# First mixer of a two-block transformer kernel: index copies ahead of the gates' exponentials, score tiles scaled ahead of the states' scan

## The chip, the cores and the metric

One Trainium2 chip, one of its cores. The metric is the device time of one launch in microseconds, the median of several runs. The profile is that of one execution.

## The reference, cut to what matters

Three transformer layers in two blocks, on 512 tokens of width 1024, in float32. The change lies in the mixer of the first layer, which does two kinds of attention on one input projection:

```python
log_a = log_sigmoid(glow @ gate_up + gate_b) / 16        # the gates
o_gla = gla_chunked(gq, gk, gv, log_a)                   # chunks of 64, states by a scan
o_gla = rms_norm(o_gla, out_norm) * silu(gr)
q = rope(rms_norm(dq, q_norm)); k = rope(rms_norm(dk, k_norm))
iq, ik = rope(iq), rope(ik)                              # the index heads
score = sum over 8 heads of relu(iq . ik) * iw           # indexer
sel = top_k(causal score, 128)                           # each query keeps 128 keys
o_dsa = softmax(q . k over sel) @ v
mix = concat(o_gla, o_dsa) @ w_out
```

In `gla_chunked` the states follow state = decay * state + k^T v from chunk to chunk, and the decays are exponentials of cumulated gates.

## The kernel before, in words

Each engine has its own program, written out by hand, and the engines meet at semaphores. A program is strictly in order: an instruction that waits holds up all behind it. Three of them matter here, TensorE (`pe`), ScalarE (`act`) and VectorE (`dve`).

**Weights.** SyncE loads them into a ring of four slots (L1281) as TensorE empties them. GpSimd splits each slot into an upper and a lower float32r half (L1879, L1882), and TensorE forms each product from three matmuls of the halves (`products`, L393 to L395). So a projected tile of 128 features by 512 tokens takes 24 matmuls (`fm_tile`). Between its halves other small pieces of work are put in (`halfway`).

**PSUM banks.** `claim(b, name)` on TensorE waits until bank b has been drained of its last use; `ready` and `was_drained` wait for a bank's content and for its release. Bank 7 is shared, in turn, by all sums and swaps that are spoken of below.

**The index tiles** (t = 12, 8, 9, 10, 11). A tile is projected, ScalarE copies it to SBUF (`idx_copy`), TensorE multiplies the copy by a permutation into bank 7 (`idx_swap`, L839), and VectorE rotates it with the position tables (`idx_rotate`, L2223 to L2225), which frees bank 7. Between them VectorE works out differences of cumulated gates (`gla_diffs`), and ScalarE makes five exponentials of these for each of two halves (`gla_exps`). Then, over 24 steps m, come the index scores and 48 rounds of top-k on VectorE (`index_add`, L2279; `topk_rounds`, L2290 to L2293); the products of the index heads on TensorE (L863) wait for the adds.

**The late loop** has steps h = 0, 1, 2, ... On TensorE two steps go with one projected tile, so that the pieces of an even h stand ahead of it and those of an odd h in its middle. For the score tile x = 0 to 7 (queries and keys of the sparse attention):

- h = 2x+3: TensorE sums the squares into bank 7 (`column_sum`, L611), ScalarE makes the reciprocal root of it with a logarithm and an exponential (`qk_rstd`, into `rs`), VectorE scales the tile with it (`qk_scale`, L2394)
- h = 2x+4: TensorE permutes the scaled tile into bank 7 (`qk_swap`, L977)
- h = 2x+5: VectorE rotates it (`qk_rotate`, L2232 to L2234), which frees bank 7

At h = 3 and 5 the states are made (`states`, L916) and VectorE scans them (`kv_scan`, L2330, L2332). From h = 8 on 16 steps of sparse attention follow one another (scores L953, softmax on VectorE and ScalarE, transposes L961, outputs L969), at h = 9, 13, 17, 20 the masks of the gated attention (`gla_mask`). From h = 4 to 19 VectorE also does one unit of the conditioning product at each step (`rest_unit`, two instructions, L2043 to L2049), whose weights ScalarE's queue loads (`rest_load`).

Of the kernel before, what the change touches and what calls it, by code (L numbers as in the profile page):

```python
# [114 lines left out]
QK_TILES = [t for name, t in LATE_TILES if name == "qk"]  # L115
# [23 lines left out]
def build(nc, A, plan):  # L139

    ctx = ExitStack()
    with ctx:
# [5 lines left out]
        def sem(name):  # L148
            if name not in sems:
                sems[name] = ctx.enter_context(nc.semaphore(name))  # L150
            return sems[name]
# [69 lines left out]
        def V(name, i=0, n=1):  # L221
            a = _V[name][0] + i
            return vecs[:, a:a + n]
# [113 lines left out]
        def ready(eng, name, i=None):  # L337

            b, k = uses[name]
            if name in by_unit:  # L340
                read, n, step = by_unit[name]
                eng.wait_ge(read, n if i is None else i * step + n)
            else:
                eng.wait_ge(full[b], full_count[name])
            return b

        def was_drained(eng, name, i=None):

            b, k = uses[name]
            eng.wait_ge(drained[b], k + 1 if i is None else i + (k + 1))  # L350
# [907 lines left out]


        n_units = sum(c for _, _, c in units)  # L1260
        n_first = ADA_FIRST * ADA_UNITS
        n_ring = n_units - n_first - 1
# [28 lines left out]
        def _(act):  # L1291
# [8 lines left out]
            def f(out, in_, func, **kw):  # L1300
                return act.activation(out, in_, func, **kw)  # L1301
# [95 lines left out]
            def rest_load(n):  # L1397

                if n >= ADA_REST * ADA_UNITS:
                    return  # L1400
                if n >= 2:
                    act.wait_ge(sem(f"rest_read{n % 2}"), n // 2)
                act.dma_start(rest_w[n % 2][:, :, :], A["ada_rest"][n, :, :, :]).then_inc(sem(f"rest_filled{n % 2}"), 16)
# [39 lines left out]
            def idx_copy(n):  # L1443

                t = TURN_ORDER[n]
                b = ready(act, ("qk", t))
                f(L0["idx"][:, t - 8, :], ps[:, b, :], ACT.Copy).then_inc(sem("idx_copied"), 1)
# [13 lines left out]
            def gla_exps(p):  # L1461
                act.wait_ge(sem("gla_diffs"), p + 1)
                f(QD[:, p, :], G["gL"][:, p, :], ACT.Exp, scale=1.0 / 16.0)
                f(KD[:, p, :], KD[:, p, :], ACT.Exp, scale=1.0 / 16.0)
                f(G["gb"][:, p, :], G["eb"][:, p, :], ACT.Exp, scale=1.0 / 16.0)
                f(L0["dec"][:, p, :], G["gL"][:, p, GCH - 1:S:GCH], ACT.Exp, scale=1.0 / 16.0)
                f(G["eb"][:, p, :], G["eb"][:, p, :], ACT.Exp, scale=-1.0 / 16.0).then_inc(sem("gla_exps"), 1)
            rest_load(2)
            for n in range(2, 5):
                if n >= 3:  # L1470
                    gla_exps(n - 3)
                idx_copy(n)
                if n == 2:
                    rest_load(3)

# [425 lines left out]
        def _(dve):  # L1901
# [8 lines left out]
            def drain(ins, b):  # L1910
                return ins.then_inc(drained[b], 1)

            def drain_link(ins, name):

                drain(ins, uses[name][0])
                was_drained(dve, name)
# [299 lines left out]
            def rest_unit(n):  # L2216
                ada_unit("rest", n, 5 if n < 2 * ADA_UNITS else 1)
# [9 lines left out]
            def qk_rotate(x):  # L2227
                t = QK_TILES[x]
                v = L0["qk"][:, t, :]
                b = ready(dve, ("qk_swap", t))  # L2230
                swapped = ps[:, b, :]
                link(tt(v, v, tab("cos128"), ALU.mult))  # L2232
                link(tt(swapped, swapped, tab("sin128"), ALU.mult))
                drain(tt(v, v, swapped, ALU.add), b)  # L2234
# [90 lines left out]
            def kv_scan(p):  # L2325
                for n in range(NCH - 1):
                    b = ready(dve, ("kv", p, n % 2))
                    kv = ps[:, b, (n // 2) * P:(n // 2 + 1) * P]
                    if n == 0:
                        ins = dve.tensor_copy(G["st"][:, p, 1, :], kv)  # L2330
                    else:
                        ins = stt(G["st"][:, p, n + 1, :], G["st"][:, p, n, :], L0["dec"][:, p, n:n + 1], kv,  # L2332
                                  ALU.mult, ALU.add)
                    if n >= NCH - 3:
                        drain_link(ins, ("kv", p, n % 2))
                    else:
                        link(ins)

            def gla_mask(head):
                b = ready(dve, ("att", head))  # L2340
                if head:
                    ready(dve, ("go", head - 1))
                for i in range(NT):
                    ins = dve.copy_predicated(L0["att"][:, i, :], C("gla_mask").bitcast(I32), ps[:, b, i * P:(i + 1) * P])
                drain(ins, b)

            def gla_norm(head):
                dve.wait_ge(sem("go_rs"), head + 1)
                o = mixed(head)
                stt(o, o, V("gla_out"), rs[:, 1, :], ALU.mult, ALU.mult).then_inc(sem("gla_normed"), 1)  # L2350
# [16 lines left out]
            def mix_split(k):  # L2367
                hi, lo = mix_halves(k)
                link(dve.tensor_copy(hi, mixed(k)))
                tt(lo, mixed(k), hi.bitcast(F32), ALU.subtract).then_inc(sem("m0_split"), 1)  # L2370

            def dsa_front(n):
                i, hd = STEPS[n]
                w = (i + 1) * P
                b = ready(dve, ("dsa_s", n))
                if n >= 2:
                    ready(dve, ("dsa_pt", n - 2))
                drain_link(stt(T["P"][:, n % 2, 0:w], ps[:, b, 0:w], HEAD_SCALE, KEEP[i][:, 0:w],
                               ALU.mult, ALU.add), ("dsa_s", n))
                dve.tensor_reduce(L0["stat"][:, n % 2, 0:1], T["P"][:, n % 2, 0:w], AX, ALU.max, negate=True)\  # L2380
                    .then_inc(sem("dsa_max"), 1)

            def dsa_back(n):
                w = (STEPS[n][0] + 1) * P
                dve.wait_ge(sem("dsa_exp"), n + 1)
                link(dve.reciprocal(L0["stat"][:, n % 2, 2:3], L0["stat"][:, n % 2, 1:2]))
                ts(T["P"][:, n % 2, 0:w], T["P"][:, n % 2, 0:w], L0["stat"][:, n % 2, 2:3], None, ALU.mult)\
                    .then_inc(sem("dsa_probs"), 1)

            def qk_scale(x):  # L2390
                t = QK_TILES[x]
                dve.wait_ge(sem("qk_rs"), x + 1)
                b = uses[("qk", t)][0]
                drain(stt(L0["qk"][:, t, :], ps[:, b, :], V("dsa_q" if t < 4 else "dsa_k"), rs[:, 0, :], ALU.mult, ALU.mult), b)  # L2394
            for h in range(LATE_ENDS + 1):
                if h % 2 and 0 <= h // 2 - 2 < len(QK_TILES):
                    qk_rotate(h // 2 - 2)
                if 0 <= h - SCORES_AT - 1 < len(STEPS):
                    dsa_back(h - SCORES_AT - 1)
                if 0 <= h - SCORES_AT < len(STEPS):  # L2400
                    dsa_front(h - SCORES_AT)
                if h in KV_AT:
                    kv_scan(KV_AT.index(h))
                if h in ATT_AT:
                    gla_mask(ATT_AT.index(h))
                if h - 1 in GO_SUM_AT:
                    gla_norm(GO_SUM_AT.index(h - 1))
                if 2 * ADA_UNITS <= 2 * ADA_UNITS + h - REST_AT < ADA_REST * ADA_UNITS:
                    rest_unit(2 * ADA_UNITS + h - REST_AT)
                if h - OUTPUTS_AT >= NT and (h - OUTPUTS_AT) % NT == 0:  # L2410
                    was_drained(dve, ("dsa_o", h - OUTPUTS_AT - 1))
                    mix_split(GH + (h - OUTPUTS_AT) // NT - 1)
                t = h // 2 - 1 - len(QK_TILES)
                if 0 <= t < 4:
                    (gate_out if h % 2 else gate_sum)(t)
                if h in (21, 25):
                    for head in range((h - 21) // 2, (h - 21) // 2 + 2):
                        gla_out(head)
                if h % 2 and 0 <= h // 2 - 1 < len(QK_TILES):
                    qk_scale(h // 2 - 1)  # L2420

            was_drained(dve, ("ada", ADA_REST - 1))
            rest = mod[:, ADA_FIRST * NT:(ADA_FIRST + ADA_REST) * NT]
# [177 lines left out]
            for hd in range(RH):  # L2601
                for j in range(-1, NT):
                    n = 5 * hd + j + 1
# [130 lines left out]
            for half in range(2):  # L2734
                st = f"f2{half}"
                with dve.Fori(0, HALF2 // 4) as i:
                    for q in range(4):
                        hi, lo = (hid2[:, part, bass.ds(i * 4 + q, 1), :] for part in range(2))
                        n = i * 4 + (half * HALF2 + q + 1)
# [138 lines left out]
```

## Time and profile before

| | |
|---|---|
| median of 3 runs | 2552.91 us (2552.74 to 2553.02) |
| the profiled execution | 2548.31 us, of which the span is 2546.5 us |
| granted TensorE clock, mean | 0.994 |
| TensorE busy | 2480.3 us, 97% |
| VectorE busy | 1078.9 us, 42% |
| ScalarE busy | 447.5 us, 18% |
| GpSimd busy | 1687.1 us, 66% |

All times are on the clock of the profiled execution, from the start of its span. PE is TensorE, DVE VectorE, ACT ScalarE, POOL GpSimd. A line number is that of the kernel shown; L1301 is the helper that issues every ScalarE operation. In a timeline the bracket gives how long the engine stood idle ahead of an instruction, and what ended it. Instructions of one line in a row are merged (x2), and their durations overlap a little on TensorE, where matmuls are pipelined. PEclk is the granted clock of TensorE, 1.00 for 2.4 GHz and 0.50 for 1.2 GHz. The index tiles are treated from 54 to 90 us, the rounds go on to 188 us, and the late loop runs from about 177 to 312 us.

### The profile page before, as it was taken

To read this page: it belongs to the slowest core of one execution; us is meant where nothing else is said; L and a number is where in the kernel's file an instruction comes from. 1 tells how busy PE (TensorE), PEld (TensorE's weight loads), DVE (VectorE), ACT (ScalarE), POOL (GpSimd) and SP (SyncE) were. 2 spreads that over 40 slices of the span, in tenths; PEclk is the share of its full clock that TensorE was granted. 3 is DMA by queue.
4 is the path that set the end of the run, shared out by engine and by line. 5 is a ranking of instruction groups with operands and counts; after the bars stand their busy time and mean duration, and the time that the engine had idled before them with its cause. 6 is when DMAs were issued, how large, how long until landed. Compare 5 with 4: busy or idle time off the path is not lost.

```text
span 2546.5 us, 31351 instructions
## 1 busy us (share of the span) xinstructions
PE 2480.3 (97%) x11679; PEld 1989.7 (78%) x11679; DVE 1078.9 (42%) x1892; ACT 447.5 (18%) x884; POOL 1687.1 (66%) x789
## 2 busy tenths in 40 slices
PE   6999999999999989999999999999999999999998
PEld 3677778888887778888888768787887887888886
DVE  5898765444347444112140123205665244431322
ACT  4213520000012420000011011113443101100000
POOL 4564367777876357777887655675444887777774
PEclk9999999999999999999999999999999999999999
DMA  6323225555522122222333211221112222222222
GB/s 258 124 75 133 75 100 186 178 188 173 190 95 75 42 68 89 99 96 94 107 132 113 84 65 59 83 92 66 59 59 91 99 92 98 91 99 91 99 99 83
DMA packets 72840, 267.28 MB, mean 105 GB/s; under 512 B 8224, under 2 KB 8496, under 8 KB 72240
## 3 DMA queue, kind: packets, MB, share of 16 engines
q1 hardware_dynamic: 59760, 215.71, 25.1%
q10 hardware_dynamic: 12992, 50.34, 5.7%
q8 instruction: 63, 1.03, 0.2%
q14 instruction: 25, 0.20, 0.0%
HBM read 261.81 MB, written 4.19 MB: 104 GB/s over the span
## 4 chain that ended last, share of the span: by engine, by line
PE 86%; DVE 8%; issue 3%; ACT 1%; POOL 1%; DMA 1%; ACTq 0%; DVEq 0%; POOLq 0%; SPq 0%
PE ps L393 24%; PE ps L394 24%; PE ps L395 24%; PE ps L591 1%; PE ps L592 1%; PE ps L590 1%; DVE big L2291 1%; DVE big L2290 1%; PE ps L1088 1%; PE ps L438 1%; PE ps L1144 1%; PE ps L611 1%; PE ps L1169 1%; DVE big L2463 1%; PE ps L1058 1%
## 5 line engine op out<-in xcount | busy, mean ns | idle before, releaser
L1879 POOL TENSOR_TENSOR uppers<-ring,ones 128x1024 fp32r<-128x1024 f32 x389 | 740.5, 1904 | 779.9 <-DMA ring<-in_stream 776.4
L1882 POOL TENSOR_TENSOR lowers<-ring,uppers 128x1024 fp32r<-128x1024 f32 x389 | 939.9, 2416 | 30.4
L393 PE MATMUL ps<-x_hi,uppers 128*128 128x512 f32 x1120 | 450.2, 402 | 0.0
L395 PE MATMUL ps<-x_hi,lowers 128*128 128x512 f32 x1120 | 436.4, 390 | 0.0
L394 PE MATMUL ps<-x_lo,uppers 128*128 128x512 f32 x1120 | 436.1, 389 | 0.0
L393 PE MATMUL ps<-hid,uppers 128*128 128x512 f32 x736 | 290.1, 394 | 0.0
L393 PE MATMUL ps<-h_hi,uppers 128*128 128x264 f32 (+1 forms) x832 | 284.9, 342 | 4.2 <-DVE od_lo L2689 3.6
L395 PE MATMUL ps<-hid,lowers 128*128 128x512 f32 x736 | 286.7, 390 | 0.0
L394 PE MATMUL ps<-hid,uppers 128*128 128x512 f32 x736 | 286.4, 389 | 0.0
L394 PE MATMUL ps<-h_lo,uppers 128*128 128x264 f32 (+1 forms) x832 | 278.9, 335 | 0.0
L395 PE MATMUL ps<-h_hi,lowers 128*128 128x264 f32 (+1 forms) x832 | 278.1, 334 | 0.0
L393 PEld LDWEIGHTS ps<-x_hi,uppers 128*128 128x128 f32 x1120 | 210.4, 188 | 51.7 <-issue 9.6
L394 PEld LDWEIGHTS ps<-x_lo,uppers 128*128 128x128 f32 x1120 | 210.4, 188 | 48.7 <-issue 6.5
L395 PEld LDWEIGHTS ps<-x_hi,lowers 128*128 128x128 f32 x1120 | 210.2, 188 | 44.6
L1301 ACT ACTIVATE gate<-ps 128x512 f32<-128x512 f32 (+3 forms) x136 | 76.4, 562 | 850.8 <-PE ps L395 701.6
L393 PEld LDWEIGHTS ps<-h_hi,uppers 128*128 128x128 f32 x832 | 156.5, 188 | 32.0 <-issue 8.8
L394 PEld LDWEIGHTS ps<-h_lo,uppers 128*128 128x128 f32 x832 | 156.5, 188 | 17.5 <-issue 0.7
L395 PEld LDWEIGHTS ps<-h_hi,lowers 128*128 128x128 f32 x832 | 156.4, 188 | 16.4
L395 PEld LDWEIGHTS ps<-hid,lowers 128*128 128x128 f32 x736 | 138.1, 188 | 29.4
L394 PEld LDWEIGHTS ps<-hid,uppers 128*128 128x128 f32 x736 | 138.3, 188 | 29.2 <-issue 1.0
L393 PEld LDWEIGHTS ps<-hid,uppers 128*128 128x128 f32 x736 | 138.2, 188 | 28.9 <-issue 1.0
L2142 DVE TENSOR_TENSOR ps<-gate,ps 128x512 f32<-128x512 f32 x40 | 27.9, 696 | 282.4 <-PE ps L395 281.0
(356 smaller groups left out, 3249.2 us busy)
## 6 DMA issues: line engine op xcount, KB each, us to landing
ring<-in_stream SPq DMA_DIRECT2D x389, 512.0 KB, 3.3
sq<-in_ada_late ACTq DMA_DIRECT2D x20, 512.0 KB, 3.2
rs<-in_ada_late ACTq DMA_DIRECT2D x20, 512.0 KB, 4.7
big<-in_ada_late ACTq DMA_DIRECT2D x16, 512.0 KB, 4.2
big<-in_stream SPq DMA_DIRECT2D x13, 512.0 KB, 16.0
gate<-in_ada_rest ACTq DMA_DIRECT2D x12, 512.0 KB, 3.2
big<-in_ada_rest ACTq DMA_DIRECT2D x12, 512.0 KB, 3.9
hbuf<-in_stream SPq DMA_DIRECT2D x4, 512.0 KB, 6.7
```

Of the source, the lines that this page charges most:

```text
L393: pe.matmul(out, upper, hi, start=start, stop=False)
L394: pe.matmul(out, upper, lo, start=False, stop=False)
L395: return pe.matmul(out, lower, hi, start=False, stop=stop)
L438: pe.matmul(ps[:, bank, 2 * (n % 2):2 * (n % 2) + 2], w[:, s, k * P:(k + 1) * P], shift_halves[:, k, :], start=k == 0 and w is uppers, sto ...
L590: pe.matmul(out, hi[:, at], upper, start=k == 0, stop=False)
L591: pe.matmul(out, hi[:, at], lower, start=False, stop=False)
L592: mm = pe.matmul(out, lo[:, at], upper, start=False, stop=k == KC - 1)
L611: pe.matmul(ps[:, b, 0:n], ones[:, :], src, start=True, stop=True).then_inc(full[b], 1)
L1301: return act.activation(out, in_, func, **kw)
L1879: pool.tensor_tensor(uppers[:, s, :], w, ones[:, 0:1].broadcast_to((P, UNIT)), ALU.mult)\
L1882: pool.tensor_tensor(lowers[:, s, :], w, uppers[:, s, :].bitcast(F32), ALU.subtract)\
L2142: tt(u, g, u, ALU.mult).then_inc(sem(st + "_hidden"), 1)
```

## The change

In the ScalarE program the copies of index tiles 10 and 11 are put ahead of the exponentials of the gates' first and second half. In the VectorE program the scaling of a score tile, so far the last thing in its step, is put ahead of the scan, the mask, the norm and the conditioning unit of that step. No instruction is added or taken away.

```diff
@@ -1467,9 +1467,9 @@
             rest_load(2)
             for n in range(2, 5):
+                idx_copy(n)
                 if n >= 3:
                     gla_exps(n - 3)
-                idx_copy(n)
                 if n == 2:
                     rest_load(3)
@@ -2399,6 +2399,8 @@
                     dsa_back(h - SCORES_AT - 1)
                 if 0 <= h - SCORES_AT < len(STEPS):
                     dsa_front(h - SCORES_AT)
+                if h % 2 and 0 <= h // 2 - 1 < len(QK_TILES):
+                    qk_scale(h // 2 - 1)
                 if h in KV_AT:
                     kv_scan(KV_AT.index(h))
                 if h in ATT_AT:
@@ -2416,8 +2418,6 @@
                 if h in (21, 25):
                     for head in range((h - 21) // 2, (h - 21) // 2 + 2):
                         gla_out(head)
-                if h % 2 and 0 <= h // 2 - 1 < len(QK_TILES):
-                    qk_scale(h // 2 - 1)
```

## Rows read from the trace of the kernel before

**Rows 1.** The page: busy us of each engine (share of the span) xinstructions.

```profile
PE 2480.3 (97%) x11679; PEld 1989.7 (78%) x11679; DVE 1078.9 (42%) x1892; ACT 447.5 (18%) x884; POOL 1687.1 (66%) x789
```

**Rows 2.** Waits of TensorE: line, releaser, us in total, times, longest.

```profile
PE ps L839 <- ACT big L1301: 3.4, 2, 1.9
...
PE ps L977 <- DVE big L2394: 3.0, 2, 1.6
```

**Rows 3.** Timeline, VectorE, 77 to 89 us: start, duration, line, operation [idle before].

```profile
77.53 0.69 DVE L2225 TENSOR_TENSOR big<-big,ps 128x512 f32<-128x512 f32 x1
...
85.51 0.69 DVE L2225 TENSOR_TENSOR big<-big,ps 128x512 f32<-128x512 f32 x1
...
88.30 0.69 DVE L2223 TENSOR_TENSOR big<-ps,big 128x512 f32<-128x512 f32 x1 [0.18 <-PE ps L839]
```

**Rows 4.** Timeline, ScalarE, then TensorE, 78 to 88 us.

```profile
78.40 0.58 ACT L1301 ACTIVATE big<-ps 128x512 f32<-128x512 f32 x1
...
79.12 1.10 PE L839 MATMUL ps<-big,consts 128*128 128x512 f32 x2 [1.94 <-ACT big L1301]
...
87.09 1.10 PE L839 MATMUL ps<-big,consts 128*128 128x512 f32 x2 [1.43 <-ACT big L1301]
```

**Rows 5.** Timeline, VectorE, 188 to 209 us.

```profile
188.67 0.29 DVE L2330 COPY big<-ps 128x128 f32<-128x128 f32 x1
...
191.30 0.75 DVE L2394 SCALAR_TENSOR_TENSOR big<-ps,vecs,rs 128x512 f32<-128x512 f32 x1
...
193.54 0.69 DVE L2232 TENSOR_TENSOR big<-big 128x512 f32<-128x512 f32 x1
...
195.00 0.69 DVE L2234 TENSOR_TENSOR big<-big,ps 128x512 f32<-128x512 f32 x1
...
202.11 1.55 DVE L2045 SCALAR_TENSOR_TENSOR ps<-gate,cond,ps 128x512 f32<-128x512 f32 x2
203.69 0.69 DVE L2232 TENSOR_TENSOR big<-big 128x512 f32<-128x512 f32 x1
...
208.57 0.75 DVE L2394 SCALAR_TENSOR_TENSOR big<-ps,vecs,rs 128x512 f32<-128x512 f32 x1 [1.28 <-ACT rs L1301]
```

**Rows 6.** Timeline, TensorE, 186 to 207 us, and 241 us.

```profile
186.69 1.12 PE L611 MATMUL ps<-sq,ones 128*128 128x512 f32 x2
...
192.20 1.10 PE L977 MATMUL ps<-big,consts 128*128 128x512 f32 x2 [1.62 <-DVE big L2394]
...
197.01 1.13 PE L611 MATMUL ps<-sq,ones 128*128 128x512 f32 x2
...
202.24 1.10 PE L977 MATMUL ps<-big,consts 128*128 128x512 f32 x2 [1.34 <-DVE big L2394]
...
205.93 0.66 PE L611 MATMUL ps<-sq,ones 128*128 128x512 f32 x1
...
241.00 1.02 PE L611 MATMUL ps<-sq,ones 128*128 128x512 f32 x2
```

**Rows 7.** Timeline, GpSimd, weight splits that began at 194 and 223 us.

```profile
193.95 2.03 POOL L1879 TENSOR_TENSOR uppers<-ring,ones 128x1024 fp32r<-128x1024 f32 x1 [3.05 <-DMA ring<-in_stream]
...
223.29 1.89 POOL L1879 TENSOR_TENSOR uppers<-ring,ones 128x1024 fp32r<-128x1024 f32 x1 [5.50 <-DMA ring<-in_stream]
```

**Rows 8.** Timeline, VectorE, parts of two rotations, 223 and 238 us.

```profile
223.31 2.42 DVE L2232 TENSOR_TENSOR big<-big 128x512 f32<-128x512 f32 x1
...
238.49 0.69 DVE L2234 TENSOR_TENSOR big<-big,ps 128x512 f32<-128x512 f32 x1
```

**Rows 9.** Windows of 1 us: PE busy (matmuls), PEclk, DMA share, GB/s.

```profile
137.00:138.00 1.00, 0.00 (x0) 1.00 0.35 49
...
139.00:140.00 1.00, 1.00 (x4) 0.87 0.48 193
...
141.00:142.00 1.00, 1.00 (x4) 0.50 0.00 0
...
143.00:144.00 1.00, 1.00 (x5) 0.93 0.00 0
```

## The prediction, made before the kernel was changed

> **What bounds the kernel now.** I read the page first: TensorE is busy for 97% of the span [rows 1], so only a change in when TensorE waits can reach the end. Next, who makes it wait: among the waits are two on the very lines that the change is about, 3.4 us in two waits at L839 for the index copies, and 3.0 us in two at L977 for the scaled score tiles [rows 2]. Everything that the change could remove outright is this 6.4 us. Then the timelines around both places, for what is late next. Behind the late loop nothing else holds TensorE for long, and the weight ring that feeds it is refilled as it empties slots, so a microsecond that TensorE wins or loses in the mixer goes to the end one for one.
>
> **Part one, index copies.** One copy of 0.58 us moves ahead of five exponentials, twice; no DMA is moved, and the load before the loop's third copy stays where it is. Copy 3 ran at 78.40 behind the exponentials; it will run around 74, before the gates' differences are there, so the exponentials lose nothing. But the swap that waits for it also needs bank 7, and bank 7 is freed by the rotation of the tile before it: that one ended at 77.53 + 0.69 = 78.22 [rows 3]. So the first swap moves from 79.12 [rows 4] only to about 78.3 (0.8 of its 1.94 us). The second needs the rotation that ended at 85.51 + 0.69 = 86.20 and moves from 87.09 to about 86.3. TensorE is then 0.8 us early, but what it feeds is VectorE: its next rotation began at 88.30 after an idle 0.18 us [rows 3], behind two multiplies of the conditioning that take no notice of the swap. VectorE is 0.17 us earlier, and from there to 188 us it is VectorE that paces (index adds and top-k rounds, with TensorE waiting at L863 for the adds). The rest of TensorE's gain is spent in longer waits there. Term one: -0.2 us (bounds: 0 and -0.8, all of it kept).
>
> **Part two, score tiles.** The step is one VectorE instruction of 0.75 us, eight times, at h = 3, 5, ... 17; it issues no DMA, and moves ahead of the states' scan (h = 3, 5), the masks, the norms and the conditioning unit of its step. What it waits for is long: from the start of the sum on TensorE to the scaling it took 205.93 to 208.57 = 2.64 us, by way of a logarithm and an exponential on ScalarE [rows 5, 6]. Before, the scan and a conditioning unit filled this wait. After, they are queued behind it. And bank 7 makes a ring: sum(x) fills it, ScalarE reads it, swap(x) takes it, rotation(x) frees it, and only then may sum(x+1) start. I follow the ring with the change, on the clock of the trace of before:
>
> The rounds end at 188.67, but the sum of tile 0 began at 186.69, so scaling 0 is possible at 189.33, where the scan began at 188.67 before: 0.7 us idle. The swap of tile 0 then needs only TensorE itself, 192.20 - 1.62 = 190.58 [rows 6]: the stall is gone, 1.6 us won for the moment. VectorE goes on with the scan (191.30 - 188.67 = 2.63) and a unit, with the scaling 193.54 - 191.30 = 2.24 [rows 5]. Rotation 0 starts at 189.33 + 2.63 + 2.24 = 194.20, where it was 193.54, 0.66 later.
>
> Its length alone is 195.00 + 0.69 - 193.54 = 2.15. But its first multiply has both operands in SBUF, and at 193.95 GpSimd begins a weight split [rows 7]. When these met at 223.29 and 223.31, the multiply took 2.42 us where it is 0.69 else, and ended 0.55 after GpSimd's 225.18 [rows 7, 8]. At 193.54 VectorE had been first, and the split took 2.03 where others take 1.9. Now VectorE comes 0.25 us second. GpSimd's slot was freed by TensorE before the swap, so the split does not move with the change. The multiply ends at 193.95 + 1.90 + 0.55 = 196.40 and the rotation at 197.86, against 196.35 without the meeting. I take the meeting, since 0.25 us is more than the small scatter of such starts, and keep both.
>
> The Trainium skill says this as a rule (SBUF — State Buffer, "Who interferes with whom"): a VectorE instruction with two SBUF inputs contends with a GpSimd instruction that reads SBUF, and whoever is second waits for the whole of the other. By that rule the meeting costs the rest of the split; the trace agrees with its 2.42 us, and the rule speaks against moving the rotation later.
>
> Sum 1 starts 0.1 us behind the rotation, at 197.95, against 197.01. Scaling 1 follows 2.64 later, 200.59, and VectorE idles for it from 197.9 on, 2.7 us. Then come the second scan, with scaling and unit 2.63 + 2.24 = 4.87, and the unit of h = 6, 203.69 - 202.11 = 1.58: rotation 1 starts at 207.04 (it was 203.69) and ends at 209.2, so sum 2 starts at 209.3 where it was 205.93: 3.4 us later. TensorE, which gets to that sum at about 197.95 + (202.24 - 1.34 - 197.01) + (205.93 - 202.24) = 205.5, stands for 3.8 us. Without the meeting the same sum gives rotation 1 at 205.54 and sum 2 at 207.8, 1.9 us later. Both stalls at L977 are gone, and one longer than both stands at the sum, L611. Term two: +3.4 us (bounds +1.9 and +3.4).
>
> After that the ring has slack. At odd steps VectorE will idle some 2 us at each scaling and does its mask, norm and unit behind it, about 3 us later than before by h = 13, but TensorE has the score, state and output products of the step to do between swap and sum. The sum at 241.00 came 1.8 us after rotation 4 had ended, at 238.49 + 0.69 = 239.18 [rows 6, 8]; with TensorE itself later by term two, I find 0.7 to 0.9 us left there. Zero, with up to 1.7 us if this and the like place at h = 17 meet a split.
>
> **Term three, the clock.** TensorE's granted clock dropped once in this stage: behind a stop that left it idle from 137 to 138 us it was 0.50, the 1.2 GHz level, for about three microseconds, 0.87 and 0.93 in those on either side [rows 9]. Made up at 2.4 GHz that is 0.13 + 3 x 0.50 + 0.07 = 1.7 us. The stops of 1.94, 1.62 and 1.34 us at the swaps [rows 4, 6] passed without it. The new one, 3.8 us with 2.5 us of waiting at sum 1 before it, is longer than any of these, so I take the drop, at 1.5 us, since part of the 1.7 falls on products that were waiting anyway. Bounds 0 and 1.7.
>
> **Sum.** -0.2 + 3.4 + 1.5 = +4.7 us. The profiled execution took 2548.31 (span 2546.5), so it would be 2553.0; it lies 4.6 us below the median of the runs, and I add the same difference to that median, 2552.91 + 4.7 = 2557.6 us.
>
> **The rivals.** About 0.2%, 5.1 us, is what a measurement of this kernel can tell from no change.
> A, the ring with meeting and clock drop, as summed: +4.7, from +4.1 to +5.4. Chance 0.40, of which 0.08 lies above 5.1.
> B, the ring, but rotation 0 gets in ahead of the split, or the clock holds: +1.7 (neither) to +3.2 (one). For it: 0.25 us is little, and 1.94 us without a drop. Chance 0.24.
> C, slower: the lateness of VectorE is not absorbed at h = 13. Rotation 4's first multiply starts about when the split of that slot does; if it comes second it ends 1.5 us later, past the slack of 0.7 to 0.9, and sum 5 waits; the same at h = 17. It decides once VectorE is over 0.8 us later against TensorE than I have it: +5.5 to +6.4, with a second clock drop up to +8. Chance 0.22.
> D, the change gives what its waits promise: nothing takes the place of the two stalls at L977, -3.0 - 0.2 = -3.2 us, 2549.7; with TensorE's early gain kept too, up to -6.4. For it the rows of the waits; against it the ring of bank 7, which stands in the code. Chance 0.09, of which 0.04 is past -5.1.
> E, neither matters: the gain of 1.6 us at the first swap and the loss at the second sum cancel, within 1 us of before. Chance 0.05.
> Slower by over 0.2%: 0.08 + 0.22 = 0.30. Faster: 0.04. Within: 0.66. The range leaves out most of D and the end of C: 2551.5 to 2561.0. A's own is 2557.0 to 2558.3.
>
> **What would show it.** L839's wait for ScalarE becomes one for the rotations (L2225), some 1.1 and 0.6 us less. L977 no longer waits. L611 waits for L2234, about 2.5 us at 195 and 3.8 us at 205. VectorE idles for ScalarE before L2394 in each odd step. L2232 near 194 us takes 2.2 us or more if it meets a split. PEclk drops near 210 us. The prediction is wrong if L611 does not wait, or if the rounds end so late (over 0.7 us behind where the trace has them) that scaling 0 never holds up the scan.

## The result, and the profile after

The changed kernel takes 2561.41 us (median of 6 runs, 2558.16 to 2565.03) against 2552.82 for the kernel before in the same rounds (2548.82 to 2553.41): 1.0039 times, 95% interval 1.0028 to 1.0049. It is 8.6 us slower, where 4.7 had been forecast as the likeliest and 8.1 was the end of the range. The profiled execution took 2563.12 us.

The page of the changed kernel, busy time of each engine (share of the span) and instructions:

```profile
PE 2492.6 (97%) x11679; PEld 1996.0 (78%) x11679; DVE 1078.4 (42%) x1892; ACT 447.2 (17%) x884; POOL 1686.9 (66%) x789
```

Against [rows 1] TensorE has the same instructions and 12.3 us more of busy time. A TensorE that stands still is not busy; busy time that grows with the same matmuls is matmuls that ran slower, which is the first sign of the clock. Not all of it belongs to the change: in the first 300 us of this execution the clock was at 1.2 GHz six times, from 33.1, 43.3, 115.0, 142.3, 203.7 and 214.0 us on, and only the last two times lie in the late loop. The kernel before has two, from 40.8 and 139.7 us on.

The waits of TensorE in the changed kernel (line, releaser, us in total, times, longest):

```profile
PE ps L611 <- DVE big L2234: 6.8, 3, 3.7
...
PE ps L863 <- DVE big L2279: 2.7, 2, 2.4
PE ps L839 <- DVE big L2225: 2.3, 2, 1.3
```

L977 is gone from the list, L839 now waits for the rotations and not for ScalarE [rows 2], and the largest new entry is L611, which did not wait for a rotation before at all.

The index tiles. TensorE's swaps, then VectorE's rotation of the last tile, from the timelines of the changed kernel:

```profile
80.67 1.12 PE L839 MATMUL ps<-big,consts 128*128 128x512 f32 x2 [1.09 <-DVE big L2225]
88.53 1.12 PE L839 MATMUL ps<-big,consts 128*128 128x512 f32 x2 [1.25 <-DVE big L2225]
```

```profile
90.43 0.69 DVE L2223 TENSOR_TENSOR big<-ps,big 128x512 f32<-128x512 f32 x1
```

This execution began the index tiles 2.38 us later than the one of before (the swap at L873 stands at 67.36 against 64.98), so times are compared from there: the first swap is 0.83 us earlier than in [rows 4], the second 0.94, and the rotation 0.25 earlier than in [rows 3].

The late loop. TensorE, VectorE and GpSimd, from the timelines of the changed kernel:

```profile
191.40 1.13 PE L611 MATMUL ps<-sq,ones 128*128 128x512 f32 x2
...
195.13 1.02 PE L977 MATMUL ps<-big,consts 128*128 128x512 f32 x2
...
202.68 1.12 PE L611 MATMUL ps<-sq,ones 128*128 128x512 f32 x2 [2.75 <-DVE big L2234]
...
207.98 1.02 PE L977 MATMUL ps<-big,consts 128*128 128x512 f32 x2
...
215.43 2.08 PE L611 MATMUL ps<-sq,ones 128*128 128x512 f32 x2 [3.70 <-DVE big L2234]
```

```profile
191.19 0.43 DVE L2293 TENSOR_SCALAR big<-big 128x512 f32<-128x512 f32 x1
194.01 0.75 DVE L2394 SCALAR_TENSOR_TENSOR big<-ps,vecs,rs 128x512 f32<-128x512 f32 x1 [2.39 <-ACT rs L1301]
...
198.88 2.29 DVE L2232 TENSOR_TENSOR big<-big 128x512 f32<-128x512 f32 x1
...
201.94 0.69 DVE L2234 TENSOR_TENSOR big<-big,ps 128x512 f32<-128x512 f32 x1
205.29 0.75 DVE L2394 SCALAR_TENSOR_TENSOR big<-ps,vecs,rs 128x512 f32<-128x512 f32 x1 [2.66 <-ACT rs L1301]
...
211.74 2.19 DVE L2232 TENSOR_TENSOR big<-big 128x512 f32<-128x512 f32 x1
```

```profile
198.73 1.89 POOL L1879 TENSOR_TENSOR uppers<-ring,ones 128x1024 fp32r<-128x1024 f32 x1 [2.89 <-DMA ring<-in_stream]
...
211.48 1.89 POOL L1879 TENSOR_TENSOR uppers<-ring,ones 128x1024 fp32r<-128x1024 f32 x1 [8.11 <-DMA ring<-in_stream]
```

Read from sum 0 (191.40), the ring is as it was laid out: scaling 0 after 2.61 us, rotation 0 after 7.48 (forecast 7.51), sum 1 after 11.28 (forecast 11.26). From there it is later than forecast: sum 2 comes after 24.03 us, where it was 19.24 before [rows 6] and 22.6 was forecast. Both rotations began just behind a weight split, by 0.15 and 0.26 us, and their first multiply took 2.29 and 2.19 us in place of 0.69. Only the first of these meetings was in the sum.

The clock, in windows of one microsecond (PE busy, PEclk, DMA share, GB/s), changed kernel:

```profile
201.00:202.00 1.00, 0.00 (x0) 1.00 0.00 0
205.00:206.00 1.00, 1.00 (x4) 0.50 0.47 86
213.00:214.00 1.00, 0.00 (x0) 0.98 0.07 29
216.00:217.00 1.00, 1.00 (x3) 0.50 0.00 0
218.00:219.00 1.00, 1.00 (x3) 0.50 0.00 0
221.00:222.00 1.00, 1.00 (x7) 1.00 0.01 4
```

The clock stood at 1.2 GHz from 203.7 to 207.1 us, 3.4 us, and from 213.9 to 220.8 us, 6.8 us. The first time it fell 1.0 us after TensorE had gone on, the second time while TensorE still stood at sum 2. The second time lasts twice as long as the one in [rows 9], which was 3.4 us too. The 2.08 us of the sum at 215.43, against 1.13 for that at 191.40, is the same thing seen in one instruction.

### The profile page after: what moved, and what is told of

Its sections match the earlier page's. It is cut to its first block, busy times and chain, and to the rows that moved or that the text cites. A ratio compares the mean times of both kernels' runs of the same rounds, so it can differ in the third digit from the quotient of the medians.

```text
span 2561.3 us, 31351 instructions
## 1 busy us (share of the span) xinstructions
PE 2492.6 (97%) x11679; PEld 1996.0 (78%) x11679; DVE 1078.4 (42%) x1892; ACT 447.2 (17%) x884; POOL 1686.9 (66%) x789
## 4 chain that ended last, share of the span: by engine, by line
PE 87%; DVE 6%; issue 3%; ACT 1%; POOL 1%; DMA 1%; ACTq 0%; DVEq 0%; POOLq 0%; SPq 0%
PE ps L393 24%; PE ps L394 24%; PE ps L395 24%; PE ps L590 2%; PE ps L592 2%; PE ps L591 2%; PE ps L1088 1%; PE ps L438 1%; PE ps L611 1%; PE ps L1144 1%; PE ps L1169 1%; DVE big L2463 1%; PE ps L1058 1%; DMA xres<-in_x 1%; DVE ps L2045 0%
```

## The experiments

A median of this kernel moves by a microsecond or two from one set of runs to the next (the kernel before: 2551.84 to 2553.24), so each experiment is read in two ways: its ratio to the kernel before in the same set of runs, and the length of one stretch in its profile, from the first product of the states (L916, h = 3) to the first gated scores (L929, h = 9). The first three rounds of the ring lie in it. Beside it stand the stretches ahead of and behind it. In the one ahead only the index copies were changed; in the one behind lie the scalings from h = 9 on. The ratio on record is not the quotient of the two medians: in e6 the median is 10.1 us over before, and the ratio of 1.0025 comes to 6.4 us.

```
                      start to   L873 to    L916 to        L929, h=9    ratio to before
                      L873       L916       L929 (PEclk)   to h=20      (95% interval)
before                64.98      120.69     27.86 (1.00)   73.17
changed               67.36      123.02     35.25 (0.85)   73.82        1.0039 (1.0028-1.0049)
changed, again        67.34      120.49     34.12 (0.90)   74.59        1.0036 (1.0022-1.0049)
e1 index copies       64.89      120.53     26.14 (1.00)   74.88        1.0000 (0.9989-1.0011)
e2 scalings           65.44      123.17     35.22 (0.85)   74.56        1.0020 (1.0007-1.0033)
e6 scalings 3, 5      67.50      123.16     35.16 (0.85)   73.18        1.0025 (1.0015-1.0035)
e7 scalings from 7    65.02      120.50     27.99 (1.00)   73.91        1.0003 (0.9995-1.0012)
e3 sums in bank 0     64.97      123.03     25.40 (1.00)   76.53        1.0002 (0.9993-1.0011)
e5 stops filled       67.30      120.47     32.24 (1.00)   74.46        1.0031 (1.0019-1.0042)
e5 again              67.36      120.50     32.31 (1.00)   74.88        1.0023 (1.0011-1.0035)
e11 table in PSUM     67.60      122.93     29.60 (1.00)   75.95        1.0016 (1.0007-1.0025)
e9 units behind       67.39      123.25     31.20 (0.89)   74.06        1.0005 (0.9995-1.0016)
e10 e9 and bank 0     67.48      120.59     26.86 (1.00)   80.44        1.0021 (1.0012-1.0030)
e4 ahead of unit      67.75      120.43     27.94 (1.00)   74.84        1.0000 (0.9991-1.0009)
e8 e4, copies, bank 0 67.71      120.22     26.19 (1.00)   74.33        0.9990 (0.9981-0.9999)
e8 again              64.97      121.54     26.18 (1.00)   74.09        0.9994 (0.9984-1.0004)
```

**e1: part one alone.** Of the diff only its first hunk.

> Part one alone: the two index copies ahead of the exponentials, the scaling where it was. Theory ring-and-clock (all of the 8.6 us comes from part two): 2552 to 2553, within 1 us of before; TensorE's waits at L839 are for L2225, about 1.1 us each, and the sum at h = 3 starts within 0.5 us of before, counted from the index tiles. Rival, that being early on TensorE makes longer stops at the index products and more time at the low clock: 2554.5 to 2556, and the clock drops twice between 110 and 150 us.

Measured: 2553.52 us, 1.0000. The waits at L839 are for L2225, 2.4 us in two; the 120.53 us to L916 are those of before within 0.2. The stretch from L916 is 1.7 us shorter than before, since TensorE did not stand at the first swap (1.62 us in [rows 6]), and the one behind it 1.7 us longer, with a granted clock of 0.98: the two together are 101.02 us and 101.03. Part one does nothing that can be measured in the time. One sign of the rival did show: the clock fell twice between 110 and 150 us, from 112.8 and from 140.1 us on. But the stretch around it is no longer for it, and e2, without the index copies, has both falls too. The rival is out by its time. The profile also shows that one stretch can differ by 1.7 us between executions with no cause in the diff, so that only larger differences, or ones seen in several profiles, are built on here (e7 and e8 have the same index copies, and there the 1.62 us at the first swap are back, as 1.58 to 1.59).

**e2: part two alone.** Of the diff only its second and third hunks.

> Part two alone: the scaling ahead of the scan, the index copies where they were. Ring-and-clock: 2559 to 2562, nearly the whole change, with the sum (L611) waiting for the rotation (L2234) 2.7 and 3.7 us. Rival that part one costs a third: 2557 to 2559.

Measured: 2559.37 us, 1.0020, 6.1 us over before; four waits at L611, 7.3 us, the longest 3.7. The stretch is that of the changed kernel, 35.22 us. The median alone would not say whether part one has a share, since its interval holds both; e1 and the stretch do.

**The changed kernel again.**

> The changed kernel once more, beside the kernels of this call: 2560 to 2563. What it is for is a second profile: the stretch from the first states (L916) to the first gated scores (L929) is 35.2 us again if what it is made of (two waits for rotations, clock drops) is no accident. If the 123.0 us from the index tiles to the states were due to the change, they are 123 again; if it is accident they may be 120.5.

Measured: 2561.55 us, 1.0036. The stretch is 34.12 us, with stops of 2.75 and 3.63 us, and a granted clock of 0.90 over it where the first profile has 0.85. The stretch ahead of it is 120.49 us this time: the 123 us of the first profile are an accident, not the change. TensorE, VectorE and GpSimd, timelines of this profile:

```profile
200.15 2.08 PE L611 MATMUL ps<-sq,ones 128*128 128x512 f32 x2 [2.75 <-DVE big L2234]
...
212.71 1.44 PE L611 MATMUL ps<-sq,ones 128*128 128x512 f32 x2 [3.63 <-DVE big L2234]
```

```profile
203.70 0.75 DVE L2394 SCALAR_TENSOR_TENSOR big<-ps,vecs,rs 128x512 f32<-128x512 f32 x1 [3.61 <-ACT rs L1301]
...
210.15 1.05 DVE L2232 TENSOR_TENSOR big<-big 128x512 f32<-128x512 f32 x1
```

```profile
208.76 1.89 POOL L1879 TENSOR_TENSOR uppers<-ring,ones 128x1024 fp32r<-128x1024 f32 x1 [7.92 <-DMA ring<-in_stream]
```

The total is near that of the first profile, and its parts differ. The clock fell earlier, at 199.7 us, so sum 1 itself ran at 1.2 GHz and scaling 1 came 3.55 us behind it and not 2.61. Rotation 1 then began 1.39 us behind its split, and its multiply took 1.05 us and not 2.19.

**e6 and e7: which of the eight scalings.** e6 scales early at h = 3 and 5 and late from h = 7 on; e7 the reverse.

```diff
+                if h % 2 and h in KV_AT and 0 <= h // 2 - 1 < len(QK_TILES):
+                    qk_scale(h // 2 - 1)
                 if h in KV_AT:
                     kv_scan(KV_AT.index(h))
...
+                if h % 2 and h not in KV_AT and 0 <= h // 2 - 1 < len(QK_TILES):
+                    qk_scale(h // 2 - 1)
```

> Scaling early only at h = 3 and 5 (ahead of the scans), at its old place from h = 7 on; index copies as changed. If the cost is made at the two scans, where scaling 1 holds up scan and units ahead of rotation 1: all of it remains, 2560 to 2562, with the waits of 2.7 and 3.7 us at L611. If it is the eight scalings together: about 2555 to 2557.

> The reverse: scaling at its old place at h = 3 and 5, early from h = 7 on. If the cost is made at the scans: 2553 to 2555, with at most 1 us of waits at L611 for rotations, and the waits at L977 back (1.3 to 1.6 us). If it is spread over the eight: 2557 to 2559.

Measured: e6 2562.01 us, 1.0025, stretch 35.16; e7 2553.15 us, 1.0003, stretch 27.99. All of the cost that can be measured is made by two scalings of eight, those ahead of a scan. The other six wait as long on VectorE (2.67 us at h = 7) and cost nothing that the median shows, with 1.0012 as the end of the interval.

**e3: the ring opened.** The sums of tiles 0 to 2 go to bank 0, which is free until h = 8.

```diff
-                    column_sum(("qk_ss", QK_TILES[x]), 7, sq[:, 0, :], sem("qk_squared"), x + 1)
+                    column_sum(("qk_ss", QK_TILES[x]), 0 if x < 3 else 7, sq[:, 0, :], sem("qk_squared"), x + 1)
```

> The changed kernel with the sums of the first three score tiles (h = 3, 5, 7) in bank 0 instead of bank 7, so that a sum no longer waits for the rotation before it. If the ring of bank 7 is the cause: the waits at L611 go, the swap of tile 2 comes 1 to 2 us ahead of where it was before the change, 2550 to 2553. Rival, that the late work of VectorE itself (scan and conditioning units behind a scaling that waits) is what costs, with or without the bank: TensorE waits as long at the next swap instead, and it stays above 2558.

Measured: 2554.28 us, 1.0002. TensorE, timeline of e3:

```profile
197.49 1.13 PE L611 MATMUL ps<-sq,ones 128*128 128x512 f32 x2
201.22 1.02 PE L977 MATMUL ps<-big,consts 128*128 128x512 f32 x2
204.85 1.02 PE L611 MATMUL ps<-sq,ones 128*128 128x512 f32 x2
209.60 1.10 PE L977 MATMUL ps<-big,consts 128*128 128x512 f32 x2 [0.20 <-DVE big L2394]
```

With the same order on VectorE, both long stops are gone, and the stretch is 25.40 us, 2.5 shorter than before. The order alone does not cost; the order with one bank for sums and swaps does. Rotation 0 met its split here too (its multiply took 2.25 us), and sum 1 did not wait for it, so a meeting costs only by way of the ring. That the median is not below before, 2554.28 against 2553.24, lies within its interval; the profile has 123.03 and 76.53 us in the stretches on either side. The clock was low for 6.8 us twice in the first of them and for 3.4 us in the second.

**e5: the clock apart from the ring.** Matmuls whose result nobody reads fill most of the two stops, so this kernel does more than the reference asks and its output is unchanged.

```diff
                     x = h // 2 - 1
+                    if x in (1, 2):
+                        for _ in range((0, 11, 15)[x]):
+                            pe.matmul(ps[:, 0, :], x_hi[:, 0, 0:P], x_hi[:, 0, :], start=True, stop=True,
+                                      skip_group_check=True)
```

> The changed kernel with matmuls that nothing reads put into TensorE's two long stops, 11 ahead of sum 1 and 15 ahead of sum 2 (about 2.5 and 3.4 us of them at 2.4 GHz), into bank 0, which is free there. The ring's delay stays, only idle time becomes busy. If the time at the low clock is the part that the prediction sized too small: no drop between 190 and 230 us, sum 2 at the same place or 1 us earlier, the loop behind it some 2.5 us shorter, 2556 to 2558.5. If the clock is not it: 2561, as the changed kernel.

> The filled kernel once more, since its profile showed 32.2 us where the changed kernel has 35.2, but its median did not follow. If the filling saves those 3 us, the median lies 2 to 3 us below the changed kernel of this call; if what it saves there is given back or was an accident, they are equal within 1 us.

TensorE, timeline of e5 (L1003 is the filling):

```profile
197.25 2.83 PE L1003 MATMUL ps<-x_hi 128*128 128x512 f32 x11
200.07 1.12 PE L611 MATMUL ps<-sq,ones 128*128 128x512 f32 x2
...
207.40 3.56 PE L1003 MATMUL ps<-x_hi 128*128 128x512 f32 x15
212.36 1.13 PE L611 MATMUL ps<-sq,ones 128*128 128x512 f32 x2 [1.41 <-DVE big L2238]
```

The clock stays at 1.00 through the stretch, twice, and it takes 32.24 and 32.31 us where the changed kernel takes 35.25 and 34.12. So 1.8 to 3.0 us of the cost are time at 1.2 GHz, and 4.4 are the ring with its meetings. (Rotation 1 began 0.72 us behind its split here, and its multiply took 1.72 us.) The medians follow this poorly: 2561.77 (1.0031) the first time, no lower than the changed kernel, and 2559.31 (1.0023) the second, 2.2 us under it in the same set of runs. The intervals overlap with that of the changed kernel both times, so that the clock's share reaches the end is shown by the profile of the stretch and not by the medians.

**e11: the meetings apart from the ring.** Rotations 0 and 1 read the cosine table from a copy in bank 0, so that the multiply has one operand in SBUF and one in PSUM. The rest is the changed kernel.

```diff
+                    was_drained(act, ("kdT", 0))
+                    f(ps[:, 0, :], tab("cos128"), ACT.Copy).then_inc(sem("table_copied"), 1)
...
-                link(tt(v, v, tab("cos128"), ALU.mult))
+                if x < 2:
+                    dve.wait_ge(sem("table_copied"), 1)
+                link(tt(v, v, ps[:, 0, :] if x < 2 else tab("cos128"), ALU.mult))
```

> The changed kernel, but rotations 0 and 1 read the cosine table from a copy in PSUM bank 0 (one more copy of 0.6 us on ScalarE while it idles), so that their first multiply has one operand in SBUF only and need not wait for GpSimd's weight split. It prices the two meetings. If each costs 1.5 us of the ring: L2232 takes 0.7 us at both, sum 1 waits 1.2 instead of 2.7 us, sum 2 starts 2.9 us earlier counted from sum 0 (21.1 instead of 24.0 us), the clock drops once at most; stretch from L916 to L929 29.7 to 31.5 us, median 2555 to 2558. If the meetings are hidden by other waits: 24 us and 2561.

VectorE, and then GpSimd, timeline of e11:

```profile
199.04 0.69 DVE L2236 TENSOR_TENSOR big<-big,ps 128x512 f32<-128x512 f32 x1
...
210.30 0.69 DVE L2236 TENSOR_TENSOR big<-big,ps 128x512 f32<-128x512 f32 x1
```

```profile
198.87 1.89 POOL L1881 TENSOR_TENSOR uppers<-ring,ones 128x1024 fp32r<-128x1024 f32 x1 [2.94 <-DMA ring<-in_stream]
```

The first rotation still begins inside a split (199.04 against 198.87), and its multiply takes 0.69 us. Sum 1 waits 1.15 us, sum 2 comes 20.95 us behind sum 0, and the stretch is 29.60 us. The median is 2555.78 us, 1.0016. Against the filled kernel's 32.3 us the two meetings, with multiplies of 2.29 and 1.72 us there, cost 2.7 us of the stretch. In the stretch the clock held, though the stop at sum 2 was as long as ever (3.74 us); behind it, at 234.5 us, it fell for 3.4 us. The ring without meetings and without the clock costs 29.60 - 27.86 = 1.7 us.

**e9 and e10: what is queued in the ring.** The conditioning units of h = 4 and 6 go behind the rotations of h = 5 and 7, into the wait for the next scaling; e10 has the sums in bank 0 as well.

```diff
                     qk_rotate(h // 2 - 2)
+                if h in (5, 7):
+                    rest_unit(2 * ADA_UNITS + h - 1 - REST_AT)
...
-                if 2 * ADA_UNITS <= 2 * ADA_UNITS + h - REST_AT < ADA_REST * ADA_UNITS:
+                if h not in (4, 6) and 2 * ADA_UNITS <= 2 * ADA_UNITS + h - REST_AT < ADA_REST * ADA_UNITS:
```

> The changed kernel with the conditioning units of h = 4 and 6 moved behind the rotations of h = 5 and 7, into the wait for the next scaling; all scalings stay early, sums stay in bank 7. Ring theory: what counts is what is queued between a scaling and its rotation, so taking 1.6 us out of it twice, and with it the meetings of the rotations with the weight splits, brings rotation 1 ahead of where it was before the change. Stretch from L916 to L929 27 to 28 us (before the change 27.9, changed 34.1 to 35.3), no long stop at L611 (under 2.5 us), 2551 to 2554. Rival, that scaling ahead of the scans costs by itself: 31 us or more, above 2556.

> The same with the first three sums in bank 0 as well: both ways to open the ring. Stretch from L916 to L929 25 to 26 us, 2 us under before the change; median 2549 to 2552, if accidents of the clock let it be seen.

e9 measured 2553.97 us, 1.0005, with 31.20 us in the stretch. VectorE, GpSimd and TensorE, timeline of e9:

```profile
197.56 0.69 DVE L2232 TENSOR_TENSOR big<-big 128x512 f32<-128x512 f32 x1
...
207.67 2.23 DVE L2232 TENSOR_TENSOR big<-big 128x512 f32<-128x512 f32 x1
```

```profile
207.46 1.89 POOL L1879 TENSOR_TENSOR uppers<-ring,ones 128x1024 fp32r<-128x1024 f32 x1 [4.03 <-DMA ring<-in_stream]
```

```profile
200.13 1.12 PE L611 MATMUL ps<-sq,ones 128*128 128x512 f32 x2
...
211.41 2.08 PE L611 MATMUL ps<-sq,ones 128*128 128x512 f32 x2 [3.77 <-DVE big L2234]
```

Half of the expectation held: the first rotation got ahead of the split and sum 1 did not wait. The second ran into a split 0.21 us behind it, TensorE stood 3.8 us and the clock dropped, so the stretch is 3 us longer than expected. The median is near before all the same. The two readings do not agree: the profiled execution took 2559.60 us, 5.6 us over the median of its own kernel, so its stretch need not be the usual one.

e10 measured 2559.34 us, 1.0021, where 2549 to 2552 had been expected. In the stretch it has 26.86 us, for 25 to 26 expected, with a second meeting (2.21 us) and a stop of 1.78 us at swap 2. Then VectorE waits for a load behind the stretch, TensorE pays for that at sum 3, and the clock is low for 6.8 us from 220.8 us on. VectorE, then TensorE, timeline of e10:

```profile
215.96 0.75 DVE L2043 TENSOR_SCALAR ps<-gate,cond 128x512 f32<-128x512 f32 x1 [2.86 <-DMA gate<-in_ada_rest]
```

```profile
219.74 1.12 PE L611 MATMUL ps<-sq,ones 128*128 128x512 f32 x2 [3.02 <-DVE big L2234]
```

The next load of the conditioning weights is issued by ScalarE once VectorE has read the unit that is in the buffer; with the unit of h = 6 read later, the load came later. The piece that was moved out of the ring took a transfer along, which I had not followed. That this order is what made the load late is read from the code and was not tested by itself.

**e4 and e8: the scaling only past the conditioning unit.** e4 is the kernel before with the scaling behind scan, mask and norm, ahead of the unit; e8 has that, the index copies as changed and the first three sums in bank 0.

```diff
+                if h % 2 and 0 <= h // 2 - 1 < len(QK_TILES):
+                    qk_scale(h // 2 - 1)
                 if 2 * ADA_UNITS <= 2 * ADA_UNITS + h - REST_AT < ADA_REST * ADA_UNITS:
                     rest_unit(2 * ADA_UNITS + h - REST_AT)
```

> The kernel before with the scaling put ahead of the conditioning unit only, behind scan, mask and norm. It takes the stop of 1.3 us at swap 1 away, but rotation 1 ends where it did, so TensorE should wait about 1.2 us for it at sum 2 (L611 for L2234) instead: stretch 27.5 to 28 us, 2552 to 2554. If stops at the swaps were simply lost time: 26.5 us.

> Index copies as changed, scaling ahead of the conditioning unit only, first three sums in bank 0: now the 1.3 us at swap 1 are kept. Stretch 25.5 to 26.7 us, 2550 to 2553.

> The one kernel that came out under the kernel before (0.9990), once more: 2550 to 2552.5 if the 1.7 us that its stretch is shorter are real gain, 2553 or more if the first time was accident.

e4: 2553.33 us, 1.0000, stretch 27.94. TensorE, timeline of e4:

```profile
203.21 1.02 PE L977 MATMUL ps<-big,consts 128*128 128x512 f32 x2
...
208.47 1.12 PE L611 MATMUL ps<-sq,ones 128*128 128x512 f32 x2 [1.49 <-DVE big L2234]
```

The stop of 1.34 us at swap 1 [rows 6] is gone, and one of 1.49 us stands at sum 2: it was never time to be had, only the place where TensorE met the ring. e8: 2551.13 us, 0.9990 (0.9981 to 0.9999), and the second time 2550.36 us, 0.9994 (0.9984 to 1.0004), with a stretch of 26.19 and 26.18 us. It is the only kernel with a median under before, by 1.9 and 1.5 us in its two sets of runs; its stretch is shorter by 1.7, of which the next gives back 0.9 to 1.2. The gain is small, and the second interval does not exclude none.

## Why the prediction missed

**The direction of the argument was right, and its size was not.** The kernel is 8.6 us slower, 4.7 was given as the likeliest, and the end of the range was passed by 0.4 us.

**Term one** held. Both swaps wait for the rotations and come 0.8 to 0.9 us earlier, VectorE is 0.25 us earlier for a forecast of 0.17, and e1 measures nothing.

**The ring** held as a mechanism, step by step, and e3 shows it from the other side: with another bank for three sums, the same order on VectorE costs nothing. Without meetings it was put at 1.9 us, and e11 has 1.7. That later steps absorb VectorE's lateness held as far as the runs can tell: e7, with the six scalings from h = 7 on early, is at 1.0003, with 0.1 us more in the stretch and 0.7 us more in the one behind it. The waits for rotations behind it were 0.2 to 0.6 us each, so rival C's place exists and its price is small; that the kernel is more than the 5.1 us slower that count as slower is for another reason than C's.

**The step that failed first** lies between sum 1 and sum 2: rotation 1 "starts at 207.04 (it was 203.69) and ends at 209.2, so sum 2 starts at 209.3". The prediction has neither a meeting nor a slow clock there. Up to sum 1 it is right within 0.04 us. From sum 1 to sum 2 it has 11.35 us, and the two profiles of the changed kernel 12.75 and 12.56. So term two, +3.4, was +4.8 and +4.6 us (24.03 and 23.86 from sum 0 to sum 2, against 19.24). In the first profile rotation 1 met its split, 1.5 us. In the second most of it, 0.9 us, is sum 1 at 1.2 GHz, and the rest is the meeting.

Both go with a fall of the clock around sum 1, which the prediction did not have. TensorE took 5.30 us from sum 1 to swap 1 in the first profile, where 3.89 was forecast. In both kernels the split followed TensorE's arrival at the swap by 3.4 to 3.6 us, so it was late too and came to lie 0.26 us ahead of the rotation. By the prediction's own times the split would have begun at about 205.3, and rotation 1, 1.7 us behind it, would have lost 0.1 us at most (an estimate from these rows and from multiplies that end 0.55 us behind the split). That the meeting needs the low clock is not shown: in e5, at 2.4 GHz, the split came 4.6 us behind the swap and the multiply took 1.72 us.

**The second is term three.** It took one fall of the clock, behind sum 2, at 1.5 us. There were two in each profile, 3.4 and 6.8 us long in the first, 3.4 and 3.4 in the second. Behind sum 2 they can be read by themselves. From sum 2 to L929 it is 7.60 us before, 7.65 in e5 and 7.63 in e11, where the clock held, and 10.20 and 9.24 us in the changed kernel: 2.6 and 1.6 us. Together with term two that is 7.4 and 6.3 us against 4.9 forecast, which is all that the stretch is longer by. The parts by experiment, 1.7 for the ring, 2.7 for the meetings and 1.8 to 3.0 for the clock, add up to the same by construction, since each is a difference of two stretches.

**What stays open** is the rest, between the 6.3 to 7.4 us of the stretch and medians of 8.6 and 9.7 us over before in the two sets of runs. A part lies behind the stretch: from L916 to h = 20 the changed kernel has 109.07 and 108.71 us against 101.03, which is 8.0 and 7.7 us more. What makes the last 0.6 to 1.4 us of this was not looked into. The profiles of the changed kernel lost 2.4 us more ahead of L873 (67.36 and 67.34 against 64.98), in a drop of the clock before any of the moved instructions. TensorE there, first the changed kernel and then the kernel before:

```profile
32.61 5.29 PE L667 MATMUL ps<-big,cond 128*1 128x512 f32 x8
```

```profile
32.65 3.59 PE L667 MATMUL ps<-big,cond 128*1 128x512 f32 x8
```

Ten of the sixteen profiles in the table have it and six do not; e4 and one of two profiles of e8, whose medians are not above before by anything measurable, are among the ten. It has no tie to the change that I could find, and that it accounts for any of the rest is not shown.

## What to carry to other kernels

When a step is pulled forward past work that used to fill its wait, follow the resource that links the steps round (here one PSUM bank for sums and swaps) for as many rounds as it is delayed, and place each later instruction against what runs beside it; a wait that goes at one point of such a ring comes back at the next, as e4 has it. A stop of TensorE can cost more than its own length: behind the stops of 3.70 and 3.63 us here the low clock took another 2.6 and 1.6 us, though behind one of 3.74 us in e11 it took nothing. A second bank for the ring took the cost of the change away without touching its order (e3), and with the gentler order of e4 it gave the only medians under before (e8).

## What the runs showed of the hardware

TensorE's clock fell to 1.2 GHz after stops of 2.75 and 3.70 us in the changed kernel, and did not after one of 3.74 us in e11, nor after one of 1.59 us and one of 1.34 us in e7. In the kernel before it did after one of 1.42 us, at 138 us, so the length of the stop does not sort these cases. It stayed there for 3.4 us in one case and 6.8 us in the next. One stretch with no edit but that of the index copies (L873 to L916) is 120.2 to 120.7 us in nine profiles, 121.5 in one and 122.9 to 123.3 us in six, with a granted clock of 0.97 to 1.00 in the nine and 0.94 in the six.

A VectorE multiply of two SBUF operands that begins 0.15 to 0.26 us behind a GpSimd multiply takes 2.19 to 2.29 us. It ends some 0.55 us behind the end of GpSimd's, also where it begins later: 0.72 us behind it took 1.72 us (e5), 1.39 us behind 1.05 us (the changed kernel again). One with an operand in PSUM at 0.17 us behind takes 0.69. The Trainium skill (SBUF — State Buffer, "Who interferes with whom") has both halves of this: two SBUF inputs contend with a GpSimd instruction that reads SBUF, one SBUF input does not. The traces agree, and e11 makes a means of it: an operand put into PSUM takes an instruction out of the contention.
